# The last megabyte of query weights as a transfer of 120 rows and one of 8

## What was changed

The half `(p, h) = (3, 1)` of the query weights, the last megabyte that SyncE loads before the result is stored, goes as two transfers, of partitions 0 to 119 and 120 to 127. Both count on the same semaphore, so the matmuls that read this half wait for 32.

```diff
@@ -61,6 +61,7 @@
 SLOTS = 14
 TAIL = 2
 WSLOTS = 6
+UNEVEN = (PAIRS - 1, 1)
@@ -329,6 +330,10 @@
             def load_query(p):
                 for h in range(2):
                     ks = slice(KD // 2 * h, KD // 2 * (h + 1))
+                    if (p, h) == UNEVEN:
+                        for a, b in ((0, 120), (120, 128)):
+                            sp.dma_start(wq[p][a:b, ks, :], wq_d[p][h, a:b]).then_inc(wq_loaded[p][h], 16)
+                        continue
                     sp.dma_start(wq[p][:, ks, :], wq_d[p][h]).then_inc(wq_loaded[p][h], 16)
@@ -587,7 +592,7 @@
                 for n in ks:
                     k = turned_ks[n]
-                    pe.wait_ge(wq_loaded[p][k // (KD // 2)], 16)
+                    pe.wait_ge(wq_loaded[p][k // (KD // 2)], 32 if (p, k // (KD // 2)) == UNEVEN else 16)
                     if p == 0:
```

## The computation

```python
q = einsum('bld,df->blf', x, w_query).reshape(B, L, PEER_HEADS, 2, D_KEY // 2)
s1, s2 = q[..., 0, :] @ keys1.T, q[..., 1, :] @ keys2.T
v1, i1 = top_k(s1, 16);  v2, i2 = top_k(s2, 16)
best, flat = top_k((v1[..., :, None] + v2[..., None, :]).reshape(B, L, 8, 256), 16)
expert = i1[flat // 16] * 128 + i2[flat % 16];  gate = softmax(best)
act = gelu(einsum('bthkd,btd->bthk', u[expert], x))
out = einsum('bthk,bthkd->btd', gate * act, v[expert])
```

## Where the time went without the edit

| | |
|---|---|
| time, median of 3 runs | 290.61 us (289.16 to 291.08) |
| profiled execution, its slowest core (core 7) | span 292.6 us |
| spans of the 8 cores in it | 289.7 to 292.6 us |
| bytes moved by one core | 92.22 MB, 315 GB/s over the span |
| of them by GpSimd's gathers | 67.11 MB, 68.2% of 16 DMA engines' span |
| of them by SyncE's transfers | 24.92 MB, 26.7% |
| TensorE, VectorE, ScalarE, GpSimd busy | 59%, 53%, 23%, 22% |

### Profiler output for the unedited kernel

How to read it: one execution, slowest core, us unless ns; L and a number is a source line. 1 busy time by engine, 2 the same in 40 slices (tenths; PEclk the granted TensorE clock), 3 DMA queues, 4 the chain that set the end, 5 groups by cost and what they waited for, 6 DMA issues and landing times.

```text
span 292.6 us, 2971 instructions; the slowest of 8 cores (289.7 to 292.6 us)
## 1 busy us (share of the span) xinstructions
PE 173.9 (59%) x994; PEld 84.9 (29%) x994; DVE 153.9 (53%) x465; ACT 67.9 (23%) x174; POOL 63.7 (22%) x73
## 2 busy tenths in 40 slices
PE   7898999999932305960975660092066029008484
PEld 4585445657621201440244210020021002002121
DVE  3556656362843437963993895434344353353461
ACT  2336336311300303024205430110030020003114
POOL 0000000000376001710360261045026106303200
PEclk9999999999985555976697595568559558857988
DMA  6999999999999999999999999999999999999950
GB/s 128 296 308 302 332 330 322 333 331 334 335 330 339 324 335 342 327 338 325 339 343 339 342 315 328 335 326 343 326 339 338 340 338 332 333 336 330 335 203 37
DMA packets 16675, 92.22 MB, mean 315 GB/s; under 512 B 2194, under 2 KB 3474, under 8 KB 7188
## 3 DMA queue, kind: packets, MB, share of 16 engines
q0 software_dynamic: 9520, 67.11, 68.2%
q1 hardware_dynamic: 7140, 24.92, 26.7%
HBM read 91.77 MB, written 0.26 MB: 315 GB/s over the span
## 4 chain that ended last, share of the span: by engine, by line
DMA 53%; PE 31%; DVE 5%; POOL 3%; ACT 3%; issue 3%; SPq 0%; DVEq 0%
DMA ring<-experts,expert 51%; PE Q L357 29%; POOL ring L838 3%; DVE ring L1132 3%; DMA x<-x_cols 2%; ACT w_diag L677 1%; PE Q L496 1%; ACT acts L677 1%; DVE weight L1140 1%; PE Q L421 0%; DVE topi L1060 0%; PE Q L572 0%; ACT junk L677 0%; ACT sq L677 0%; PE Q L470 0%
## 5 line engine op out<-in xcount | busy, mean ns | idle before, releaser
L357 PE MATMUL Q<-ring,w_diag 128*64 128x512 f32 x256 | 74.0, 740 | 94.1 <-ACT w_diag L677 94.1
L1132 DVE CUSTOM_DVE_ANT_0 ring<-ring,Q 128x1024 f32<-128x1024 f32 x64 | 77.2, 1220 | 89.1 <-DMA ring<-experts,expert 85.8
L838 POOL DMA_INDIRECT ring<-experts,expert x62 | 58.4, 942 | 192.3 <-PE Q L357 105.6
L357 PEld LDWEIGHTS Q<-ring,w_diag 128*64 128x64 f32 x256 | 21.3, 170 | 144.8 <-ACT w_diag L677 113.2
L357 PE MATMUL Q<-wq,hT 128*64 128x128 f32 x256 | 22.5, 298 | 16.3 <-issue 16.2
L677 ACT ACTIVATE acts<-dots,ss 128x8 f32<-128x8 f32 (+2 forms) x10 | 3.0, 299 | 105.8 <-DVEq L1135 105.8
L357 PEld LDWEIGHTS Q<-wq,hT 128*64 128x64 f32 x256 | 17.3, 148 | 21.9 <-issue 21.9
L677 ACT ACTIVATE w_diag<-small_t,weight 128x64 f32<-128x64 f32 x64 | 17.9, 339 | 18.6 <-PE Q L357 15.4
L357 PE MATMUL Q<-w_conv,x 128*32 128x512 f32 (+1 forms) x96 | 16.6, 600 | 0.0
L677 ACT ACT_TABLE_LOAD x12 | 15.4, 1283 | 0.9 <-PEq L1239 0.7
L357 PE MATMUL Q<-w_first_t,x 128*128 128x160 f32 (+2 forms) x96 | 14.1, 323 | 1.4 <-DVE x L891 1.4
(11 more groups left out here) (200 smaller groups left out, 180.3 us busy)
## 6 DMA issues: line engine op xcount, KB each, us to landing
wq<-w_query SPq DMA_DIRECT2D x8, 1024.0 KB, 22.4
w_conv<-w_conv SPq DMA_DIRECT2D x12, 512.0 KB, 16.2
x<-x_cols SPq DMA_DIRECT2D x8, 264.0 KB, 7.6
w_out_conv<-w_out SPq DMA_DIRECT2D x2, 1024.0 KB, 22.0
w_out_att<-w_out SPq DMA_DIRECT2D x2, 1024.0 KB, 25.3
w_first_t<-w_first SPq DMA_DIRECT2D x8, 208.0 KB, 7.7
ring<-experts,expert POOLq DMA_INDIRECT x62, 23.3
w_uq_t<-w_uq SPq DMA_DIRECT2D x1, 768.0 KB, 12.6
```

Of the source, the lines that this page charges most:

```text
L357: return nc.tensor.matmul(out, lhsT, rhs, start=start, stop=stop)
L838: nc.gpsimd.indirect_dma_start(ring[:, n % SLOTS, :], None, experts_d, bass.IndirectOffsetOnAxis(ap=expert[:, p, j:j + 1], axis=0)).then_i ...
L1132: V.tensor_tensor_reduce(out=ring[:, i % SLOTS, 0:D], in0=ring[:, i % SLOTS, 0:D], in1=Q[0][:, :], scale=1.0, scalar=0.0, op0=ALU.mult, op ...
```

## A guess before measuring

The prediction took the DMA engines to bound the kernel to 281 us. Relieving one engine of 3.1 us could end it up to 3 us earlier; about half was expected: 290.6 - 1.5 = 289.1 us, range 287.0 to 291.3 us.

## On the chip

The kernel now needs 1.0% more time.

| | before | with the change |
|---|---|---|
| time, median (lowest to highest) of 6 runs | 290.62 us (289.16 to 291.59) | 293.20 us (292.41 to 295.04) |
| ratio, 95% interval | | 1.010 [1.0078, 1.0123] |
| profiled execution: time, span of its slowest core | span 292.6 us | 293.34 us, 291.5 us |
| bytes moved by one core | 92.22 MB | 92.22 MB |

The kernel is slower by 2.6 us (1.0%). The spans of the two profiles can't be subtracted: a time lies 1.8 us above its longest span here (293.34 against 291.5), so the profile of before, with 292.6 us, shows an execution slower than those that were timed. The kernel before was therefore profiled a second time, beside the experiments, and later rows of before come from that profile.

A forecast was written before the change was run, and what follows sets the result against it.

The forecast's parts named there:

- The kernel is bound by its DMA engines up to the end, and the weights are not awaited.: First microseconds to 281 us: DMA busy share 0.99 mid-kernel and from 270 us; last weights land long before the third pair's matmuls.
- So neither the bytes nor the early waits change, and only who carries the bytes can matter.: Whole kernel: the cut only redistributes rows among engines; a megabyte stays 3.1 us of all 16 engines at 334 GB/s.
- 120 rows go to fifteen engines, the other 8 to eight.: Last weights megabyte: fifteen engines take eight rows each, eight of them one more (0.39 us); the sixteenth is relieved of 3.1 us.
- The slowest engine lags by up to 4.7 us, and relieving it gives about 1.5 us.: At the end: last full gather lands at 280.7 us, mean engine through it at about 276.0; up to 3 us gain, half expected.
- The way to the other side: At the end: the laggard is one of eight engines taking an extra row, so 0.4 us later, 291.0 us; no separate chance.

## Afterwards

### Why the prediction was wrong

The prediction was 289.1 us, 1.5 us faster, with a range up to 291.3; measured were 293.2 us, 2.6 us slower. **The main cause:** cut across its rows, the last megabyte of the query weights makes all DMA engines slower while it drains: 261 GB/s instead of 334 from 74 to 86 us (means of the eight cores) at an unchanged busy share, net 0.66 MB or 2.0 us by estimate. As what follows is bound by DMA, the time wasn't made up. That the cut does it is shown by runs; why it does is an inference from them: a transfer of 128 rows spreads its writes over all of SBUF, the on-chip memory, and in a transfer of other rows several engines can write into the same part of it at once.

Point by point:

- *The kernel is bound by its DMA engines up to the end, and the weights are not awaited.* Right. It is why a slow megabyte costs its full time: with only this megabyte cut into 64 and 64 rows, a wait for gathers on one core began 3.1 us late at 119 us and the one at 219 us still 2.4 us late.
- *"So neither the bytes nor the early waits change, and only who carries the bytes can matter."* This is the step that failed. The bytes stayed, but the time of each byte did not. The busy share of the DMA engines can't show this: it was 0.99 before and 1.01 in the slow stretch. The term that was missing is the rate. With only the last megabyte cut into 64 and 64 rows, which leaves no engine relieved or loaded, the kernel took 1.0107 [1.0074, 1.0141] of the time before, 2.6 us more, the same loss as the change; with all eight megabytes cut so it took 1.043, at 243 GB/s instead of 334 from 57 to 76 us (means of the eight cores).
- *120 rows go to fifteen engines, the other 8 to eight.* Supported: with all eight megabytes cut into 120 and 8 the hardware queue's mean share of the engines fell from 0.99 to 0.95 while the weights flowed, and each cut added 7 packets, 15 + 8 in place of 16. The step was right and of no use.
- *The slowest engine lags by up to 4.7 us, and relieving it gives about 1.5 us.* The gain is not borne out. There is a lag: on the slowest core of the kernel before, the mean engine was done at 282.3 us, and the busy share was still 0.06 from 284 to 285 us and 0.04 from 285 to 286, about one of sixteen engines, which ended some 3 us behind the mean one. But which engine that is, and whether it is the relieved one, no trace shows. No run shows a gain: with all eight megabytes cut, 120 and 8 rows lost 15.2 us and 64 and 64 rows 11.9 us. Whether some relief hides under the loss wasn't separated.
- *The way to the other side*, 0.4 us for one more row on eight engines, had the right sign with a sixth of the size and not the main mechanism. Over eight megabytes the cut into 120 and 8 rows did lose 0.4 us per megabyte more than the cut into 64 and 64, which would be that price; for the last megabyte alone the two lost the same 2.6 us.

That the place of the rows can do it is shown by two kernels whose code differs in nothing else. With 2.1 MB of extra loads into rows 32 to 95 the kernel took 6.4 us more, the price of the bytes at full rate; into rows 0 to 63, 12.4 us more, with 193 to 238 GB/s while they flowed. No run took rows 0 to 119 alone to see the same of them. It is not mainly the number of transfers: each megabyte cut in two along the row, 128 rows each, cost 3.5 us for all eight, where the cut into 64 and 64 rows cost 11.9.

By the Trainium skill (DMA: Bandwidth & Descriptors, "The descriptor swizzle") a transfer of 128 rows gives each of the 16 engines the rows of one port of its own. The runs fit that, 334 GB/s with 128 rows against 243 with 64 and 64 (means of the eight cores), but no trace shows which engine wrote which row.

Open remains how much a given cut costs. Cut into 32, 64 and 32 rows the eight megabytes lost 12.1 us, where the middle 64 rows alone should have gone at full speed; cut into 16 rows each they lost 11.1 us and kept 251 GB/s (mean of the eight cores), where about 115 was expected. One reading is that each engine works down its own queue, the engines drift apart, and transfers to different rows mix: four in a row to the same half of SBUF are then the worst case (6.1 us above the price of their 2.1 MB, 2.9 us per MB), and mixed ones cost about 1.4 us per MB. This was argued, not tested. Another reading of the 12.1 us fits as well: the middle 64 rows free and the other 4.2 MB at 2.9 us per MB, which makes 12.2; but the same price on 64 and 64 rows would make 24 us, and 11.9 were measured. Nor is it known why the last megabyte alone, cut into 64 and 64 rows, cost 2.6 us, where it cost 1.5 us as one of eight; behind it the gathers begin. The share of the small transfer of 8 rows in the 2.6 us of the change is open too, as it wasn't run alone.

### What to carry to other kernels

Where DMA is the limit, leave bulk loads at all 128 rows, and cut along the row if they must be cut (3.5 against 11.9 us here); if a load has 64 rows, rows 32 to 95 did far better here than 0 to 63 (6.4 against 12.4 us). Before moving bytes between DMA engines, ask whether the move keeps the rate: read GB/s beside the busy share, since a share of 1.0 tells how long engines are occupied and not what they carry.

### What the runs showed of the hardware

- From 60 to 72 us, with four extra transfers of 64 rows, the eight cores moved 315 to 341 GB/s (rows 32 to 95) or 193 to 238 GB/s (rows 0 to 63), with the same size and number.
- Transfers of 16 rows kept 220 to 273 GB/s on the eight cores when 64 of them were queued one behind the other.
- Two transfers with rows of 4 KB instead of one with rows of 8 KB cost some 0.4 us per MB: 312 against 334 GB/s from 57 to 76 us, means of the eight cores of two chips.
- The mean busy share of the DMA engines stayed at 1.0 while their rate fell by a quarter (1.02 at 243 GB/s with all eight megabytes cut into 64 and 64 rows).
- A cut of one transfer into 64 and 64 rows added 16 packets, into 120 and 8 rows 7.
- After the slow stretch of the changed kernel the rate rises above its usual level for a while (386 GB/s in the slice from 87 to 95 us of the slowest core). Part of the loss comes back there; why isn't known.
